# Gathering rows two items ahead and turning activations inside the next up pass in a routed-expert kernel

## The diff under test

The gather of an item now runs two items ahead, and `turn_gathered` of item i+1 comes first behind the up pass of item i. Its result goes to bank 6, and the copied rows lie in `sig`. The turning of activations stands inside the next item's up pass, ahead of weight tile 3, or behind the item loop for the last item of an expert. VectorE's copy to `xgT` stands ahead of the activation's products. In the prologue the table's chain waits for one count product, not two, and the first one-hots, the first gather and its turning come behind the table; the numbers of `stay_busy` products change, and the gather of item 1 stands ahead of the first up pass.

```diff
--- before
+++ after
@@ -179,7 +179,7 @@
         blocks = sb("blocks", [E, 8])
         item_sel = sb("item_sel", [3 * E, ITEMS])
         items_past = of_kz(ITEMS)
-        pos_item = sb("pos_item", [P, TH, ITEMS])
+        pos_item = sb("pos_item", [P, TH, ITEMS + 1])
 
         T_ID = E + 2
         tab = cols[0:1, 0:T_ID + E].bitcast(I32)
@@ -189,7 +189,7 @@
         of_mod = carve(mod_add[:, :, :].rearrange("p a b -> p (a b)"))
         xgT_flat, actT, glu, lin, sig, ohgT = (of_mod(S) for _ in range(6))
         act_sb = lin
-        ohg = sig.rearrange("p (h t) -> p h t", h=TH)
+        ohg = glu.rearrange("p (h t) -> p h t", h=TH)
         ohg_h = lin[:, 0:TH * CAP].rearrange("p (h s) -> p h s", h=TH)
         xgT = xgT_flat.rearrange("p (b j s) -> p b j s", b=2, j=4)
         gateT = mod_mul[0:E, 0, 0:S]
@@ -199,7 +199,7 @@
         b_down_y = mod_mul[96:P, 1:3, :].rearrange("p a b -> p (a b)")
         act_kept = bd[:, :, :, :].rearrange("p a k n -> p (a k n)").rearrange("p (b n) -> p b n", b=8)
         rows = act_kept[:, 7, :]
-        xg_tok = act_kept[:, 6, :]
+        xg_tok = sig
         zero = rows.bitcast(BF16)
         scrap = halves(page_q)
         squares = store[:, 21 * 2048 + 1024:22 * 2048]
@@ -685,14 +685,15 @@
                 a.wait_ge(gather_done, i + 1)
                 a.activation(xg_tok, bank[7][:, 0:256], ACT.Copy).then_inc(xg_copied, 1)
 
-            copy_gathered(0)
             a.wait_ge(blocks_ready, 3)
             a.wait_ge(posT_done, 1)
             a.activation(posT[:, :], bank[3][0:E, 0:S], ACT.Identity, bias=blocks[:, 7:8]).then_inc(posT_ready, 1)
             a.wait_ge(posT_done, 2)
             a.activation(gateT, bank[6][0:E, 0:S], ACT.Copy).then_inc(posT_ready, 1)
+            copy_gathered(0)
 
             def sigmoid(i):
+                a.wait_ge(xgT_done, i + 2)
                 a.wait_ge(glu_ready, i + 1)
                 a.activation(sig, glu, ACT.Sigmoid, scale=ALPHA).then_inc(sig_ready, 1)
 
@@ -702,18 +703,21 @@
                 a.activation(rows, bank[6][:, 0:256], ACT.Copy).then_inc(rows_ready, 1)
 
             a.wait_ge(tab_ready, 1)
+            copy_gathered(1)
             with a.Fori(0, E) as p:
                 first, end = items_at(a, p)
                 sigmoid(first)
-                copy_gathered(first + 1)
-                a.wait_ge(actT_done, first + 1)
+                a.wait_ge(act_ready, first + 2)
+                copy_gathered(first + 2)
+                a.wait_ge(actT_done, first + p + 2)
                 a.activation(actT, bank[5][:, 0:256], ACT.Copy).then_inc(actT_ready, 1)
                 a.activation(c_act[:, 0:1], eps[:, 0:1], ACT.Copy).then_inc(act_stored, 1)
                 with a.If(first + 1 < end):
                     with a.Fori(first + 1, end) as i:
                         sigmoid(i)
-                        copy_gathered(i + 1)
-                        a.wait_ge(actT_done, i + 1)
+                        a.wait_ge(act_ready, i + 2)
+                        copy_gathered(i + 2)
+                        a.wait_ge(actT_done, i + p + 2)
                         a.activation(act_kept[:, bass.ds((i - first + 7) & 7, 1), :],
                                      bank[5][:, 0:256].rearrange("p (o n) -> p o n", o=1), ACT.Copy)\
                          .then_inc(act_stored, 1)
@@ -943,7 +947,7 @@
 
 
             hu, dn = bank[4], bank[6]
-            gathered, turned = bank[7][:, 0:256], bank[7][:, 256:512]
+            gathered, turned = bank[7][:, 0:256], bank[6][:, 256:512]
             act_turned, hot_turned = bank[5][:, 0:256], bank[5][:, 256:512]
 
             def gather(i):
@@ -987,7 +991,7 @@
                         pe.wait_ge(u2T_ready, h + 1)
                     elif k == 4:
                         if h == 0:
-                            stay_busy(8)
+                            stay_busy(10)
                         pe.wait_ge(u2T_ready_v, h + 1)
                     ins = pe.matmul(bank[0][:, E * h:E * h + E], u2T[:, k, P * h:P * h + P], w_router_sb[:, k, :],
                                     start=(k == 0), stop=(k == KT - 1))
@@ -1004,8 +1008,7 @@
             pe.matmul(bank[1][:, E:2 * E], before[:, :], mask[:, 1, :], start=True, stop=False)
             pe.matmul(bank[1][:, E:2 * E], ones[:, :], mask[:, 0, :], start=False, stop=True).then_inc(pos_done, 1)
 
-            gather(0)
-            turn_gathered(0)
+            stay_busy(9)
             pe.wait_ge(blocks_ready, 2)
             pe.matmul(bank[2][0:E, 2 * E:3 * E + 2], blocks_b, ahead_of, start=True, stop=True)
             pe.matmul(bank[2][0:1, 3 * E + 2:4 * E + 2], expert_id[:, 0:1], at_place[:, 0:E], start=True, stop=True)\
@@ -1018,7 +1021,10 @@
                 ins = pe.transpose(bank[6][0:E, P * h:P * h + P], gate[:, h, :], ident[:, :])
             ins.then_inc(posT_done, 1)
 
+            gather(0)
             turn_hot(0)
+            stay_busy(2)
+            turn_gathered(0)
             pe.wait_ge(posT_ready, 1)
             pe.wait_ge(sel_ready, 1)
             for h in range(TH):
@@ -1067,14 +1073,23 @@
                 ins.then_inc(y_biased, 1)
                 pe.wait_ge(y_biased, 2)
 
-            def up(i, p):
+            def turn_act(i):
+                pe.wait_ge(act_ready, i + 2)
+                for b in range(2):
+                    ins = pe.transpose(act_turned[:, P * b:P * b + P], act_sb[:, P * b:P * b + P], ident[:, :])
+                ins.then_inc(actT_done, 1)
+
+            def up(i, first, p):
 
                 pe.wait_ge(bsel_ready, p + 1)
+                pe.wait_ge(xg_ready, i + 1)
                 for c in range(4):
                     pe.matmul(hu[32 * c:32 * c + 32, :], bsel[:, :], b_up_parts[:, 512 * c:512 * c + 512],
                               start=True, stop=False, skip_group_check=True, tile_position=(0, 32 * c))
-                pe.wait_ge(xg_ready, i + 1)
                 for k in range(KT):
+                    if k == 3:
+                        pe.wait_ge(ohgT_ready, first + 1)
+                        turn_act(i - 1)
                     at, use = slot_of(p, k)
                     pe.wait_ge(w_slot[at], 16 * use + 16)
                     for c in range(4):
@@ -1082,12 +1097,6 @@
                                         ring[:, at, 512 * c:512 * c + 512], start=False, stop=(k == KT - 1),
                                         skip_group_check=True, tile_position=(0, 32 * c))
                     ins.then_inc(slot_used[k], 1)
-
-            def turn_act(i):
-                pe.wait_ge(act_ready, i + 1)
-                for b in range(2):
-                    ins = pe.transpose(act_turned[:, P * b:P * b + P], act_sb[:, P * b:P * b + P], ident[:, :])
-                ins.then_inc(actT_done, 1)
 
             def down(i, p):
 
@@ -1109,8 +1118,8 @@
 
             def spread_gate2(end):
 
-                pe.wait_ge(act_ready, end)
-                pe.wait_ge(xg_ready, end + 1)
+                pe.wait_ge(act_ready, end + 1)
+                pe.wait_ge(xg_copied, end + 2)
                 for to, (at, kept, _) in zip((4, 7), gate2_rows):
                     ins = pe.matmul(bank[to][:, :], ones[at:at + 1, :], kept, start=True, stop=True, tile_position=(at, 0))
                 ins.then_inc(gate2_done, 1)
@@ -1118,16 +1127,17 @@
             pe.wait_ge(tab_ready, 1)
             first, end = 0, end_of(0)
             gate_items()
+            gather(1)
             pe.wait_ge(b_up_ready, 1)
             for p in range(E):
                 with pe.Fori(first, end) as i:
-                    up(i, p)
-                    gather(i + 1)
+                    up(i, first, p)
+                    pe.wait_ge(rows_ready, first + 1)
+                    turn_gathered(i + 1)
+                    gather(i + 2)
                     if p < E - 1:
                         following = end_of(p + 1)
-                    turn_gathered(i + 1)
-                    pe.wait_ge(ohgT_ready, first + 1)
-                    turn_act(i)
+                turn_act(end - 1)
                 if p == 0:
                     zero_y()
                 if p == 1:
@@ -1160,6 +1170,7 @@
                 link(v.reciprocal(stat[:, at:at + w], stat[:, at:at + w]))
 
             v.memset(eps[:, :], EPS).then_inc(eps_ready, 1)
+            link(v.memset(pos_item[:, :, ITEMS:ITEMS + 1], -BIG))
 
             v.wait_ge(csig_ready, 1)
             link(v.tensor_tensor(c_act[:, :], c_col[:, :], c_sig[:, :], ALU.mult))
@@ -1448,11 +1459,7 @@
             v.tensor_tensor(gate, gate, both(allow[:, :, 1:2]), ALU.mult).then_inc(posm_ready, 1)
 
             v.wait_ge(numbers, 1)
-            v.wait_ge(pos_done, 2)
-            for h in range(TH):
-                ins = stt(out=oh[:, h, :], in0=iota_s[:, :], scalar=bank[1][:, E * h:E * h + 1],
-                          in1=mask[:, h, 0:1].to_broadcast([P, CAP]), op0=ALU.is_equal, op1=ALU.mult)
-            ins.then_inc(oh_ready, 1)
+            v.wait_ge(pos_done, 1)
```

(30 more changed lines are left out.)

## What the kernel has to compute

```python
def moe_ffn(hid, w_router, b_router, w_up, b_up, w_down, b_down):
    # hid (1,256,1024); 32 experts, top 4; w_up (32,1024,2048), w_down (32,1024,1024), float32
    logits = (t @ w_router + b_router)
    top_logit, top_e = lax.top_k(logits, TOP_K)
    gate = jax.nn.softmax(top_logit, axis=-1)
    ...                       # tokens sorted by expert
    def expert_block(args):
        hu = t_pad[tok] @ w_up[e] + b_up[e]
        x_glu = jnp.minimum(hu[:, 0::2], SWIGLU_LIMIT)
        x_lin = jnp.clip(hu[:, 1::2], -SWIGLU_LIMIT, SWIGLU_LIMIT)
        act = x_glu * jax.nn.sigmoid(SWIGLU_ALPHA * x_glu) * (x_lin + 1.0)
        return act @ w_down[e] + b_down[e]
    ...                       # rows times their gates, summed per token

def reference(...):
    c_act = jax.nn.silu(c)
    mod = c_act @ w_ada[l] + b_ada[l]
    shift1, scale1, gate1, shift2, scale2, gate2 = jnp.split(mod[:, None, :], N_MOD, axis=-1)
    u = rms_norm(x, g_pre_mix[l]) * (1.0 + scale1) + shift1
    y = token_mixer(u, ...)   # attention and RG-LRU branches, w_mix_out
    x = x + gate1 * rms_norm(y, g_post_mix[l])
    u = rms_norm(x, g_pre_moe[l]) * (1.0 + scale2) + shift2
    y = moe_ffn(u, ...)
    x = x + gate2 * rms_norm(y, g_post_moe[l])
```

## The kernel as it stood

| what | us |
|---|---|
| time, median of 3 runs (1310.26 to 1310.75) | 1310.69 |
| time of the profiled execution | 1311.79 |
| span of the profiled execution | 1310.0 |
| PE busy | 1126.8 (86%) |
| DVE busy | 376.2 (29%) |
| ACT busy | 253.5 (19%) |
| first up pass, 338.25 to 347.78 | 9.53 |
| an up pass of a later item (from 760.95) | 7.07 |
| bytes moved by DMA | 468.96 MB, mean 358 GB/s |

### One profiled run, no edit

How to read it: one execution, slowest core, us unless ns; L and a number is a source line. 1 busy time by engine, 2 the same in 40 slices (tenths; PEclk the granted TensorE clock), 3 DMA queues, 4 the chain that set the end, 5 groups by cost and what they waited for, 6 DMA issues and landing times.

```text
span 1310.0 us, 27382 instructions
## 1 busy us (share of the span) xinstructions
PE 1126.8 (86%) x10545; PEld 556.1 (42%) x10545; DVE 376.2 (29%) x885; ACT 253.5 (19%) x551; POOL 45.9 (4%) x114
## 2 busy tenths in 40 slices
PE   3999989999899796787999789997696997879996
PEld 1887767875344241132444134442131431314442
DVE  2467667744311121021222022121010211202123
ACT  1116854202111110010111111111010110101112
POOL 3000001023000000000000000000000000000000
PEclk9999999999898997798999899998899997989998
DMA  9976535563799999999999997899999999999997
GB/s 373 325 269 242 194 121 194 175 265 142 308 379 418 416 417 417 418 417 418 417 406 417 417 417 305 337 417 417 418 416 416 417 416 417 417 418 417 392 416 303
DMA packets 96339, 468.96 MB, mean 358 GB/s; under 512 B 8526, under 2 KB 9784, under 8 KB 60392
## 3 DMA queue, kind: packets, MB, share of 16 engines
q1 hardware_dynamic: 93584, 465.60, 88.3%
q10 hardware_dynamic: 2312, 1.72, 0.4%
q0 software_dynamic: 368, 0.57, 0.2%
HBM read 465.76 MB, written 2.10 MB: 357 GB/s over the span
## 4 chain that ended last, share of the span: by engine, by line
PE 43%; SPq 28%; DMA 17%; DVE 6%; issue 3%; ACT 2%; DVEq 0%; ACTq 0%
SPq L441 27%; PE gate_ps L1081 13%; DMA store<-in_w_up_dram 12%; PE y_ps L817 8%; PE bank L1100 7%; PE y_ps L905 4%; PE y_ps L1054 2%; PE y_ps L937 2%; DMA store<-in_w_in_dram 2%; DMA store<-in_w_down_dram 2%; DMA store<-in_w_ada_dram 1%; PE gate_ps L1089 1%; DVE mod_add L1519 1%; DVE mod_add L1522 1%; DVE mod_add L1515 1%
## 5 line engine op out<-in xcount | busy, mean ns | idle before, releaser
L1081 PE MATMUL gate_ps<-store,mod_add 128*32 128x512 f32 x3392 | 429.9, 645 | 69.6 <-DMA store<-in_w_up_dram 69.5
L1081 PEld LDWEIGHTS gate_ps<-store,mod_add 128*32 128x32 f32 x3392 | 106.0, 113 | 350.1 <-issue 183.0
L1100 PE MATMUL bank<-store,mod_add 128*32 128x256 f32 x3392 | 201.9, 387 | 21.9 <-DMA store<-in_w_down_dram 21.8
L1515 DVE TENSOR_SCALAR mod_add<-gate_ps 128x256 f32<-128x256 f32 x53 | 22.5, 425 | 568.5 <-PE gate_ps L1081 568.5
L817 PE MATMUL y_ps<-store 128*128 128x256 f32 x656 | 150.5, 387 | 3.7 <-DMA store<-in_w_in_dram 2.4
L1100 PEld LDWEIGHTS bank<-store,mod_add 128*32 128x32 f32 x3392 | 103.7, 111 | 111.3 <-DMA store<-in_w_down_dram 31.2
L817 PEld LDWEIGHTS y_ps<-store 128*128 128x128 f32 x656 | 125.2, 194 | 25.5 <-issue 5.4
L697 ACT ACTIVATE mod_add<-mod_add 128x256 f32<-128x256 f32 x53 | 22.1, 417 | 450.1 <-DVE mod_add L1515 450.1
L702 ACT ACTIVATE bd<-bank 128x256 f32<-128x256 f32 x53 | 20.4, 384 | 269.0 <-PE bank L1100 269.0
L1054 PE MATMUL y_ps<-bd,mod_add 32*128 32x256 f32 x864 | 63.3, 404 | 7.8 <-issue 0.9
L1540 DVE COPY mod_add<-gate_ps 128x256 f32<-128x256 f32 x53 | 22.5, 425 | 146.0 <-PE y_ps L1054 146.0
(11 more groups left out here) (326 smaller groups left out, 864.9 us busy)
## 6 DMA issues: line engine op xcount, KB each, us to landing
store<-in_w_up_dram SPq DMA_DIRECT2D x256, 1024.0 KB, 20.8
store<-in_w_down_dram SPq DMA_DIRECT2D x128, 1024.0 KB, 24.0
store<-in_w_ada_dram SPq DMA_DIRECT2D x12, 2048.0 KB, 12.4
store<-in_w_in_dram SPq DMA_DIRECT2D x10, 2048.0 KB, 9.4
store<-in_w_br_attn_dram SPq DMA_DIRECT2D x2, 2048.0 KB, 7.8
store<-in_w_br_lru_dram SPq DMA_DIRECT2D x2, 2048.0 KB, 8.0
store<-in_w_mix_out_dram SPq DMA_DIRECT2D x2, 2048.0 KB, 8.5
store<-in_x_dram SPq DMA_DIRECT2D x1, 1024.0 KB, 5.4
```

Source lines behind the costliest of these rows:

```text
L1081: ins = pe.matmul(hu[32 * c:32 * c + 32, :], xgT[:, k % 2, k // 2, :], ring[:, at, 512 * c:512 * c + 512], start=False, stop=(k == KT - 1) ...
L1100: ins = pe.matmul(dn[32 * r:32 * r + 32, 0:256], actT[:, P * b + 32 * q:P * b + 32 * q + 32], ring[:, at, D * b + 256 * r:D * b + 256 * r ...
L1515: v.tensor_scalar(glu, bank[4][:, 0:512:2], LIMIT, None, ALU.min).then_inc(glu_ready, 1)
```

## Timing with the edit

Run time stayed within half a per cent, down by 0.31%.

The changed kernel takes 1306.53 us (median of 9 runs) against 1310.69 us for the kernel before (9 runs beside them). The ratio is 0.9969, 95% interval 0.9958 to 0.9980, so it is faster by 2.6 to 5.5 us. One of the nine executions of the changed kernel was a slow one (6104.62 us) and is left out of the ratio; without it the median is about 1306.5 us. The profiled execution took 1303.62 us with a span of 1301.8 us; it is the shortest of its kernel, and part of its distance to 1310.0 us lies ahead of the change: VectorE's first operation on the router's sums starts at 322.24 us instead of 324.46.

The account below looks back on a forecast made before the run. The weight stream was taken to set the time from 338 to 1300 us. Gains of 2.0 (five-item expert), 2.0 (two four-item experts) and 1.5 us (head) sum to 5.5 us, giving 1305.2 us, range 1301.0 to 1309.5 us.

Parts of the forecast that it names:

- the head: Prologue and first up pass: table about 1.3 us earlier, that pass up to 1 us later; net gain 1.5 us.
- the four-item experts: Item boundaries of the two experts with four items, gaps of 1 to 2 us: gain about 1.0 us each.
- the five-item expert: Item boundaries of the expert with five items: 4 x 0.6 - 0.35 = 2.0 us gained.
- a perhaps: First up pass: perhaps a higher clock (9.53 us against 7.07), helping to pay for its later start.
- the 0.35 us charged for the earlier copy: The xgT copy standing before the product: a cost of about 0.35 us once per expert.
- The strongest way to slower: Expert 0's slots held 3 us longer, up-pass transposes costing as much as removed waits: 1314 us; slower by over 0.2%: 0.08.

## Looking back

### Why the prediction was right in the sum and wrong in its parts

The forecast was 1305.2 us, 5.5 us below the kernel before; 1306.53 us was measured, a ratio of 0.9969 (0.9958 to 0.9980), so 4.1 us below. Side and range held, the parts did not, and that the sum came near is in part luck: 1.6 us too little for the head stood against 2.0 us too much for the four-item experts.

**Main cause.** The weight stream sets the time, and it stalls where PE holds the slots of the ring. The gain comes mostly from the first expert, whose three items now free their slots 3.15 us sooner (58.84 us instead of 61.99 behind the start of routing), because the new prologue keeps PE at its full clock. With the eleven filler products taken out again (and two in the router) the changed kernel took 1310.47 us (ratio 1.0005, 0.9994 to 1.0017), no gain at all; that the filler matters is shown by this, but the trace of that kernel ties only 1.2 us of the loss to the prologue. The new prologue in the old loop gave a ratio of 0.9984 (0.9974 to 0.9993), and filler products alone, put into the old kernel, 0.9989 (0.9979 to 1.0000). In all eight traces 370.5 to 371.1 us lie between the first expert's last down pass and the five-item expert, so those microseconds stay in the sum. In the two profiled executions the last down pass of the kernel ends 5.3 us sooner behind the start of routing: 3.15 of it from the first expert, 2.27 from the five-item expert, less 0.1 in all elsewhere.

**Head: predicted 1.5 us, measured 3.1.** The table came 1.38 us sooner, as forecast (1.3). But it is not what counts: with the stream held back by 1.7 us (counted from the first count product), the changed kernel took 1306.20 us (ratio 0.9970, 0.9959 to 0.9980), and no loss is seen within these intervals. What counts is the first expert's work on PE. Its first up pass was forecast to begin up to 1 us later and began 0.17 us sooner; the pass itself fell from 9.53 us to 7.56, which the forecast named as a perhaps and put no full price on; two boundaries gave 1.06 us. The sum is 3.2 us. The step that was mis-sized is the clock of that pass. The granted clock was 0.50 from 334 to 342 us (1.2 GHz) behind pauses, in 4 us of which PE was busy for 2.02, and 1.00 (2.4 GHz) in the changed kernel, where it was busy for 3.73. Filler products alone, in the old kernel, brought that pass to 7.04 us. The Trainium skill, "TensorE: Matmul & The Clock Gate", section "HAM oscillation — how this bites in real kernels", describes pauses between bursts of matmuls that put the array back to the low clock, so that the next burst starts slow. The traces agree that the pass behind the pauses starts slow, but here these were several short ones (idle times of 0.58, 0.50 and 0.89 us between 330 and 334) and not one wait for a transfer as in the kernel of that section.

**Five-item expert: predicted 2.0 us, measured 2.3 in the profiled execution, but not dependably.** The boundary shrank by 0.53 us (9.83 to 9.30), where 0.6 was forecast (the first one of the expert by 0.99), the 0.35 us charged for the earlier copy stand against 0.29 us more from the start of the last up pass on, and from the last tile of its first up pass to its last down pass the expert took 66.32 us instead of 68.59. The new loop with the old prologue, however, took 1310.42 us (ratio 1.0001, 0.9992 to 1.0011) and 68.59 us in that expert: its gather took 1.94 us there and not 1.07, as PE, between waits for weights, was at the low clock from 752 to 761 us. The changed kernel waited for weights too and had its low clock earlier, from 747 to 750. Without filler and with the late stream it was 68.8 and 68.7 us, again with the clock at 0.50 when the item work began. So the waits are saved, but where the low clock falls decides whether the time is, and that it fell well in the profiled execution is luck. In the new loop with the old prologue the last expert lost another 2.0 us, as told below.

**Two four-item experts: predicted 2.0 us, at most 0.6 measured.** This is the step that failed. From the first expert's last down pass to the five-item expert it is 370.69 us before and 370.72 after, with one of the two between them. I had taken their dips in the DMA share for gaps of 1 to 2 us that the change would close; the first was 0.7 us in all (shares of 0.87 and 0.84 in 4 us), and closing part of it moved nothing. At the second the dip was larger (shares of 0.80, 0.57 and 0.77 in the 6 us from 1215) and became smaller (0.73 and 0.95 in the 4 us from 1208), and the stream's lead over the kernel before (by the landing of an expert's last weights, counted from the start of routing) grew there from 5.5 to 6.1 us. But with the new prologue in the old loop the lead grew by 0.7 us over the same stretch, so no gain of the change is shown. Behind the five-item expert the kernel before took 473.13 us to the last down pass and the changed one 473.20.

**A cost that was not foreseen.** ScalarE now waits for the turned rows ahead of each sigmoid, and the table load of 1.28 us, which ran under the up pass, starts behind it, once in each of 32 experts (measured idle time before it: 377.8 us, ended by PE's turning, instead of 41.7). The Trainium skill, "ScalarE: Activation LUTs", section "What ACT_TABLE_LOAD costs", gives about 1283 ns for the load, as the row shows, and some 1380 ns of drain; no such drain shows here, where the load ends at 345.16 and the activation starts at 345.18. Because most experts wait for the stream, PE's 24 us of added waiting cost next to nothing, except in the last expert: its down pass began late, ran partly at the low clock (5.35 us) and no longer waited for weights. It ended 1.87 us behind the landing of the last weights, where the kernel before needed 1.11. With one small sigmoid ahead of the waits the time was 1.11 us again, and the kernel took 1304.20 us, ratio 0.9959 (0.9944 to 0.9974). All three old-loop kernels have 1.11 us, all four with the new loop and the late load 1.40 to 3.13; the 3.13 us are those of the new loop with the old prologue, which is 2.0 us of its missing gain in that trace. That the load costs 0.3 to 2.0 us at the end is so seen in the traces; the times alone don't prove it.

**The strongest way to slower** (1314 us: a longer prologue, the clock falling again, dear transposes inside the up pass) did not come. The transposes took 0.44 us, and the filler kept the clock. The kernel without filler shows that the first half of it was a real danger: it reached 1310.47 us.

What stays open: how often each place falls to the low clock over many executions, since each kernel has one trace; and how the 4.1 us divide exactly, as loop and prologue are not independent (the new prologue alone gives 2.1 us, the new loop alone 0). Nor is it shown why the span ends 10.5 us behind the last down pass in all five kernels with the new loop and 11.1 to 12.0 us in the three with the old one.

### What to carry to other kernels

In a kernel whose weight stream is full, look for the one place early on where compute releases buffers late; the microseconds won there are carried by the stream to the end, while a start of the stream that was moved by 1.7 us, with the release left as it was, made no difference that could be measured. Price a prologue by the clock of the pass behind it and not by its waits alone: keeping TensorE busy while VectorE works can be worth more than shortening the chain. When a wait is added in front of an activation, see whether its table load can still run ahead of that wait.

### What the runs showed of the hardware

- The granted clock can be low in a place where PE looks busy: the first down pass of the first expert took 5.29 us without filler, at a clock of 0.72 from 366 to 372 us, and 3.66 us in the changed kernel, with the same instructions and the same waits of 0.63 and 0.35 us ahead of it in both; with all of the filler and a later stream it took 5.27 us. What PE did just before does not tell alone whether the clock falls at a place; one trace of each kernel is too little to say how often it does.
- A table load runs ahead of a wait that belongs to its own activation (41.7 us of idle time before the 32 loads, put down to issue) but not ahead of one more wait in front of that one (377.8 us, put down to PE).
- Moving the start of a full stream by 1.7 us changed the time by no more than the intervals allow (ratios 0.9970 and 0.9969, each within 0.0011). Where the release of its first slots came sooner, by 3.15 us in the changed kernel, a fixed point 370.5 to 371.1 us later came sooner by as much.
